# The last expert's rows placed by one-hot products, all other experts' rows gathered during its job

### What is the reference?

```python
def moe_ffn(x, norm_g, w_router, w_gate, w_up, w_down):
    h = rmsnorm(x, norm_g).reshape(-1, D_MODEL)          # 256 x 1024
    logits = (h @ w_router).astype(jnp.float32)          # 8 experts
    top_val, top_idx = lax.top_k(logits, TOP_K)          # TOP_K = 2
    gates = jax.nn.softmax(top_val, axis=-1)
    combine = jnp.sum(jax.nn.one_hot(top_idx, N_EXPERTS, dtype=jnp.float32)
                      * gates[..., None], axis=1)
    y = jnp.zeros(h.shape, jnp.float32)
    for e in range(N_EXPERTS):                           # w_gate[e], w_up[e]: 1024 x 3584; w_down[e]: 3584 x 1024
        y = y + combine[:, e:e + 1] * swiglu(h, w_gate[e], w_up[e], w_down[e]).astype(jnp.float32)
    return y.astype(x.dtype).reshape(x.shape)
# the trunk returns x + moe_ffn(x, ...)
```

### What does the change do?

Expert 7 is now always the last job, and further jobs of other experts come before it, so the job list is built by another formula. The first and the last job have bodies of their own outside the loop. The last job does not prepare a next one. Its output rows stay on the chip: they are split into a high and a low part, and one-hot matrices, made and transposed during job 0, place them on their tokens by eight products into PSUM; VectorE adds them with a gate summed over both choices. The four indirect gathers wait for all jobs but the last, and their additions to x stand in the last job's down products. Expert 7's slots in HBM hold zeros for them. The output is written in four quarters.

```diff
-        JOB_COUNT = 15
+        JOB_LAST = 15
         def job_loops(eng, body):
-            with eng.Fori(0, NE) as j:
+            body(Job(0), first=True)
+            eng.wait_ge(rt_done, 1)
+            n_last = eng.value_load(job_list[0:1, JOB_LAST:JOB_LAST + 1], min_val=NE - 1, max_val=NE + 2)
+            with eng.Fori(1, n_last) as j:
                 body(Job(j))
-            eng.wait_ge(rt_done, 1)
-            n_over = eng.value_load(job_list[0:1, JOB_COUNT:JOB_COUNT + 1], min_val=0, max_val=3)
-            with eng.If(n_over > 0):
-                with eng.Fori(0, n_over) as k:
-                    body(Job(k + NE), further=True)
+            body(Job(n_last), last=True)
...
-            sp.dma_start(y_slots[NE * P:].rearrange("(j p) d -> j p d", p=P), a["c_unused"][NE * P:].rearrange("(j p) d -> j p d", p=P)).then_inc(slots_cleared, 16)
+            sp.dma_start(y_slots[(NE - 1) * P:].rearrange("(j p) d -> j p d", p=P), a["c_unused"][(NE - 1) * P:].rearrange("(j p) d -> j p d", p=P)).then_inc(slots_cleared, 16)
...
+            def job_loads(job, first=False, last=False):
+                if first:
+                    expert = 0
+                elif last:
+                    expert = NE - 1
+                else:
+                    expert = sp.value_load(job_list[0:1, bass.ds(job.j, 1)], min_val=0, max_val=NE - 1)
                 gate_up_pair(job, expert, 2, 0)
                 with sp.Fori(0, 2) as i:
                     for c in range(1, 4):
                         for q in (0, 2):
                             gate_up_pair(job, expert, q, c, i * 3 + c, i)
-                sp.wait_ge(x_sent, 16 * 2 * NB)
-                sp.wait_ge(gather_mm, job.j + 1)
-                sp.dma_start(x_slot[:, :], x_slots[bass.ds((job.j + 1) * P, P), :]).then_inc(x_slot_in, 16)
+                if not last:
+                    sp.wait_ge(x_sent, 16 * 2 * NB)
+                    sp.wait_ge(gather_mm, job.j + 1)
+                    sp.dma_start(x_slot[:, :], x_slots[bass.ds((job.j + 1) * P, P), :]).then_inc(x_slot_in, 16)
                 for d in range(0, FE_KC // 2, 2):
                     load_expert_pair(job.down(d), a["down"][bass.ds(expert, 1), d:d + 2].rearrange("o s p n -> p (o s) n"))
-                after = Job(job.j + 1)
-                sp.wait_ge(rt_done, 1)
-                expert = sp.value_load(job_list[0:1, bass.ds(after.j, 1)], min_val=0, max_val=NE - 1)
-                gate_up_pair(after, expert, 0, 0)
+                if not last:
+                    after = Job(job.j + 1)
+                    sp.wait_ge(rt_done, 1)
+                    expert = sp.value_load(job_list[0:1, bass.ds(after.j, 1)], min_val=0, max_val=NE - 1)
+                    gate_up_pair(after, expert, 0, 0)
             job_loops(sp, job_loads)
-            for b in range(NB):
-                sp.wait_ge(sum_done, b + 1)
-                sp.dma_start(out[0, b * P:(b + 1) * P], x[:, b, :]).then_inc(out_done, 16)
-            sp.wait_ge(out_done, 16 * NB)
+            for c in range(2):
+                for b in range(NB):
+                    sp.wait_ge(sum_done, c * NB + b + 1)
+                    sp.dma_start(out[0, b * P:(b + 1) * P, c * 512:c * 512 + 512], x[:, b, c * 512:c * 512 + 512]).then_inc(out_done, 16)
+            sp.wait_ge(out_done, 16 * 2 * NB)
...
                         act_transposes((j + 1) * FE_CHUNKS)
-                        slot_transposes(j + 1)
+                        if not last:
+                            slot_transposes(j + 1)
+                    if first and d == 7:
+                        pe.wait_ge(last_pick, 1)
+                        for b in range(NB):
+                            ins = transpose(tb[:, 3, b * P:b * P + P], pick[:, b, :])
+                        ins.then_inc(last_pick_tr, 1)
                     if d == n_down - 2:
                         pe.wait_ge(et_lo, (j + 1) * FE_CHUNKS + 1)
                     expert_slab(job.down(d), aet_hi, aet_lo, 2 * d, 2, D, d == 0, d == n_down - 1, outs)
             job_loops(pe, job_products)
+            def place_rows(y, event, c):
+                pe.wait_ge(event, c + 1)
+                for b in range(NB):
+                    o = (acc, tb)[c][:, b, :]
+                    ins = nc.tensor.matmul(o, row_of[:, b, :], y[:, 4 * c:4 * c + 4, :].rearrange("p k t -> p (k t)"), start=y is xs_hi, stop=y is xs_lo)
+                    if y is xs_lo:
+                        ins.then_inc(placed, 1)
+            pe.wait_ge(row_of_done, 1)
+            place_rows(xs_hi, y_hi_done, 0)
+            place_rows(xs_lo, y_lo_done, 0)
+            place_rows(xs_hi, y_hi_done, 1)
+            place_rows(xs_lo, y_lo_done, 1)
...
+            def y_out(job, first):
                 j = job.j
                 wait_multiplied(act, job.down(FE_KC // 2 - 1))
-                act.wait_ge(y_sent, 16 * j)
+                if not first:
+                    act.wait_ge(y_sent, j * 16)
                 nc.scalar.copy(y_e[:, :], acc[:, 2:4, :].rearrange("p i n -> p (i n)")).then_inc(y_done, 1)
                 act.wait_ge(y_done, j + 1)
                 nc.scalar.dma_start(y_slots[bass.ds(j * P, P), :], y_e[:, :]).then_inc(y_sent, 16)
-            def job_rounding(job, further=False):
+            def job_rounding(job, first=False, last=False):
                 j = job.j
                 def chunk(c, first, i=0):
...
                     split_slot(job.down(d))
                     if d == 3:
                         act_out((j + 1) * FE_CHUNKS, slice(24, 28))
-                        gather_out(j + 1)
-                after = Job(j + 1)
-                for q in range(2):
-                    split_slot(after.gate_up(q, 0))
-                y_out(job)
+                        if not last:
+                            gather_out(j + 1)
+                if not last:
+                    after = Job(j + 1)
+                    for q in range(2):
+                        split_slot(after.gate_up(q, 0))
+                    y_out(job, first)
+                else:
+                    wait_multiplied(act, job.down(FE_KC // 2 - 1))
+                    for c in range(2):
+                        nc.scalar.copy(xs_hi[:, 4 * c:4 * c + 4, :], acc[:, 2 + c, :].rearrange("p (k t) -> p k t", t=P)).then_inc(y_hi_done, 1)
...
+            n_over = upto[:, NE - 1:NE]
+            expert_at = over[:, 5:7, :].rearrange("p i e -> p (i e)")
+            step(G.tensor_scalar(expert_at, iota[:, 0:16], n_over, None, ALU.subtract))
+            step(G.tensor_scalar(expert_at, expert_at, 0.0, None, ALU.max))
+            step(G.tensor_tensor(expert_at[:, 1:4], expert_at[:, 1:4], small[:, 40:43], ALU.add))
+            step(G.tensor_scalar(expert_at[:, JOB_LAST:JOB_LAST + 1], n_over, float(NE - 1), None, ALU.add))
+            G.tensor_copy(job_list[:, :], expert_at).then_inc(rt_done, 1)
...
+                expert, own_job = top_f[:, :, i:i + 1], slot_f[:, 4 * i + 2, :, 3:4]
+                step(G.tensor_scalar(own_job, expert, 0.5, None, ALU.is_gt))
+                step(G.tensor_scalar(own_job, own_job, n_over, None, ALU.mult))
+                step(G.tensor_tensor(own_job, own_job, expert, ALU.add))
                 step(G.tensor_tensor(own, hot[:, :, :], rank[:, :, :], ALU.mult))
                 total(place, own)
                 for b in range(NB):
                     step(G.tensor_tensor(more[:, b, :], hot[:, b, :], upto, ALU.mult))
                 total(job, more)
-                step(G.tensor_scalar(job, job, float(NE - 2), None, ALU.add))
-                step(G.tensor_tensor(job, job, expert, ALU.subtract))
+                step(G.tensor_scalar(job, job, -1.0, None, ALU.add))
+                step(G.tensor_tensor(job, job, own_job, ALU.subtract))
                 step(G.tensor_scalar(past, place, float(P) - 0.5, None, ALU.is_gt))
                 step(G.tensor_tensor(job, job, past, ALU.mult))
-                step(G.tensor_tensor(job, job, expert, ALU.add))
+                step(G.tensor_tensor(job, job, own_job, ALU.add))
...
-            n_over = pool.value_load(job_list[0:1, JOB_COUNT:JOB_COUNT + 1], min_val=0, max_val=3)
-            pool.wait_ge(y_sent, n_over * 16 + NE * 16)
+            n_last = pool.value_load(job_list[0:1, JOB_LAST:JOB_LAST + 1], min_val=NE - 1, max_val=NE + 2)
+            pool.wait_ge(y_sent, n_last * 16)
...
+            def last_rows():
+                for b in range(NB):
+                    ins = V.tensor_scalar(pick[:, b, :], iota[:, :], rank[:, b, NE - 1:NE], None, ALU.is_equal)
+                ins.then_inc(last_pick, 1)
+                step(V.tensor_tensor(gate2[:, :, 5:6], hot1[:, :, NE - 1:NE], gate2[:, :, 3:4], ALU.mult))
+                step(V.tensor_tensor(gate2[:, :, 6:7], hot2[:, :, NE - 1:NE], gate2[:, :, 4:5], ALU.mult))
+                settle()
+                step(V.tensor_tensor(gate2[:, :, 7:8], gate2[:, :, 5:6], gate2[:, :, 6:7], ALU.add))
+            def add_rows(b, i):
```

(62 more changed lines are left out.)

### Where does the old version spend its time?

One profiled execution on the slowest core, in us unless ns is written; L12 is line 12 of the kernel. 1 busy time (PEld: TensorE's weight loads), 2 busy tenths in 40 slices (PEclk: granted clock), 3 DMA queues, 4 the chain that ended last, 5 costly groups with the idle time before them and its releaser, 6 DMA issues.

```text
span 1658.8 us, 20567 instructions
## 1 busy us (share of the span) xinstructions
PE 1594.3 (96%) x7664; PEld 1327.9 (80%) x7664; DVE 1243.1 (75%) x1063; ACT 1083.7 (65%) x1005; POOL 39.4 (2%) x79
## 2 busy tenths in 40 slices
PE   7989999999899989899999999999999999999995
PEld 5879999778678867778888888888888888888884
DVE  5995446476457554589789898888898997997995
ACT  5555444455556555577777877877777877777773
POOL 0000000000000000610000000000000000000000
PEclk9999999999999999799999999999999999999998
DMA  7105565545465532499999999999999999999996
GB/s 304 66 1 167 177 211 212 203 175 209 171 235 200 194 109 95 168 395 391 374 364 387 379 388 376 368 391 365 369 398 380 364 390 364 373 387 367 383 378 228
DMA packets 67478, 475.05 MB, mean 286 GB/s; under 512 B 5475, under 2 KB 5987, under 8 KB 15844
## 3 DMA queue, kind: packets, MB, share of 16 engines
q1 hardware_dynamic: 63362, 465.23, 73.8%
q10 hardware_dynamic: 2914, 4.96, 0.8%
q0 software_dynamic: 1152, 4.19, 0.7%
HBM read 467.03 MB, written 15.73 MB: 291 GB/s over the span
## 4 chain that ended last, share of the span: by engine, by line
PE 83%; DVE 8%; ACT 3%; DMA 3%; issue 2%; ACTq 0%; POOLq 0%; POOL 0%; SPq 0%; DVEq 0%
PE acc L816 17%; PE acc L811 16%; PE acc L812 16%; PE acc L505 9%; PE acc L510 9%; PE acc L506 9%; PE tb L494 4%; DVE sb_conv_t L1398 4%; DVE sb_w_lo L1311 2%; ACT sb_w_hi L878 2%; DMA sb_raw<-in_gate_up 1%; PE acc L719 1%; PE tb L743 1%; DMA sb_raw<-in_down 1%; PE tb L745 1%
## 5 line engine op out<-in xcount | busy, mean ns | idle before, releaser
L1311 DVE TENSOR_TENSOR sb_w_lo<-sb_raw,sb_w_hi 128x2048 fp32r<-128x2048 f32 (+2 forms) x434 | 957.5, 2233 | 280.1 <-ACT sb_w_hi L878 279.2
L878 ACT CAST sb_w_hi<-sb_raw 128x2048 fp32r<-128x2048 f32 (+2 forms) x434 | 801.0, 1867 | 298.7 <-PE acc L510 118.6
L811 PE MATMUL acc<-sb_w_hi,sb_xs_hi 128*128 128x512 f32 x896 | 355.7, 397 | 3.7 <-DVE sb_xs_lo L1625 2.5
L812 PE MATMUL acc<-sb_w_hi,sb_xs_lo 128*128 128x512 f32 x896 | 350.2, 391 | 0.0
L505 PE MATMUL acc<-sb_w_hi,sb_xt_hi 128*128 128x512 f32 (+1 forms) x672 | 246.2, 368 | 1.4 <-DVE sb_xt_lo L1349 1.1
L506 PE MATMUL acc<-sb_w_hi,sb_xt_lo 128*128 128x512 f32 (+1 forms) x672 | 243.7, 364 | 0.0
L816 PE MATMUL acc<-sb_w_lo,sb_xs_hi 128*128 128x512 f32 x896 | 241.5, 391 | 1.7 <-DVE sb_w_lo L1311 1.7
L811 PEld LDWEIGHTS acc<-sb_w_hi,sb_xs_hi 128*128 128x128 f32 x896 | 168.8, 188 | 41.1 <-ACT sb_w_hi L878 4.5
L816 PEld LDWEIGHTS acc<-sb_w_lo,sb_xs_hi 128*128 128x128 f32 x896 | 166.9, 188 | 41.5 <-DVE sb_w_lo L1311 6.9
L812 PEld LDWEIGHTS acc<-sb_w_hi,sb_xs_lo 128*128 128x128 f32 x896 | 169.0, 189 | 33.9
L811 PE MATMUL acc<-sb_w_hi,sb_aet_hi 128*128 128x512 f32 x448 | 175.1, 391 | 0.0
(11 more groups left out here) (204 smaller groups left out, 1114.5 us busy)
## 6 DMA issues: line engine op xcount, KB each, us to landing
sb_raw<-in_gate_up SPq DMA_DIRECT2D x113, 2048.0 KB, 9.7
sb_raw<-in_down SPq DMA_DIRECT2D x56, 2048.0 KB, 9.8
sb_raw<-in_fixed SPq DMA_DIRECT2D x31, 2048.0 KB, 7.6
sb_raw<-in_fixed SPq DMA_DIRECT2D x16, 1376.0 KB, 6.0
sb_bias_t<-in_bias SPq DMA_DIRECT2D x16, 384.0 KB, 3.6
sb_x_slot<-x_slots SPq DMA_DIRECT2D x8, 512.0 KB, 10.5
y_slots<-sb_y_e ACTq DMA_DIRECT2D x8, 512.0 KB, 8.1
sb_raw<-in_fixed SPq DMA_DIRECT2D x2, 1024.0 KB, 8.5
```

What stands on the lines that cost most here:

```text
L811: nc.tensor.matmul(o, xh[:, k0 + kk, :], wh[:, kk, col], start=first and kk == 0, stop=False)
L812: nc.tensor.matmul(o, xl[:, k0 + kk, :], wh[:, kk, col], start=False, stop=False)
L878: nc.scalar.copy(w_hi[:, slab.ring, 0:n], raw[:, slab.raw, 0:n]).then_inc(hi_done, 1)
L1311: V.tensor_tensor(w_lo[:, slab.ring, 0:n], raw[:, slab.raw, 0:n], w_hi[:, slab.ring, 0:n].bitcast(f32), ALU.subtract).then_inc(lo_done, 1)
```

### How fast was the old version?

| | us |
|---|---|
| median of 3 (lowest, highest) | 1663.74 (1659.64, 1665.05) |
| the profiled execution, its own time | 1660.71 |
| its span in the trace | 1658.8 |
| PE busy / DVE busy / ACT busy | 1594.3 / 1243.1 / 1083.7 |
| POOL busy | 39.4 |
| granted TensorE clock, mean | 0.982 of full speed |
| HBM traffic | 467.03 MB read, 15.73 MB written |

### What was predicted before the run?

The prediction took TensorE to bound the expert stage, with a serial tail after its last product. Its terms, 12 + 0.7 - 1.3 - 0.7 = 10.7 us saved, gave 1653 us, range 1648 to 1658.

### What happened to the run time?

Change in run time: -1.1%.

| | before | after |
|---|---|---|
| median, us (lowest, highest) | 1664.03 (1659.64, 1665.05), 4 runs | 1644.82 (1642.75, 1648.27), 4 runs |
| the profiled execution's own time, us | 1660.71 | 1643.38 |
| its span, us | 1658.8 | 1641.5 |
| first expert product starts, us | 680.76 | 680.65 |
| last expert product starts, us | 1638.62 | 1633.91 |

The ratio is 0.989, 95% interval 0.9875 to 0.9905: 18 us faster (19.2 by the two medians), more than was forecast. The spans differ by 17.3 us. Of these, 12.5 lie behind the start of the last expert product and 4.6 between the first and the last one, where little was expected to change.

What follows compares the result with a forecast made beforehand.

Steps and rivals of the forecast that it cites:

- The tail: After the last expert product: store and gathers leave a serial tail of about 19.8 us, which gives 12 us.
- the placement products: In the tail: eight products, at most 0.21 us each since 43 took 9.19 us, mostly hide behind copies and remainders.
- Transposes of a next job's rows gone from the last job: In the last job: its transposes of a next job's rows go, about 1 us of TensorE.
- two new ones in job 0: In job 0: two placement transposes take back 0.3 us.
- The gathers in the weight stream: In the last job: gathers of 2 MB now meet the weight stream, charged 1.3 us.
- The 0.8 us that stood in one stretch behind the scatter of job 0: Early in job 0: TensorE lost 0.8 us beside a 2 MB scatter, the measure for the gathers' charge.
- Additions during the down products and unrolled bodies: In the last job's down products: four 1024-column VectorE additions, with the unrolled bodies, charged 0.7 us more.
- that inside the jobs only the last one changes: In the jobs: three changes inside the last job, two transposes in job 0, no term for the other jobs.
- net of 10.7 us: Whole kernel: tail 12, transposes 0.7, gathers -1.3, additions and unrolled bodies -0.7 give 10.7 us, hence 1653 us.

### Why the time fell by more than was predicted

The prediction was 1653 us with a range of 1648 to 1658; the median is 1644.82 us. It had the direction and the main cause, and missed a second one. The change is 18 us faster (ratio 0.989, interval 0.9875 to 0.9905; 19.2 us by the medians), by two causes. The first, 12.5 us of the 17.3 by which the profiled spans differ, is the tail: store, gathers and additions of the last job's rows stood one after the other behind the last expert product, and now only a split, eight products and four half additions do. The second, 6.2 us by the trace, is that ScalarE's two table loads per job left the job loop: 0.88 us in each of the seven jobs behind the first. What is left over, 1.5 us the other way, is the gathers' cost (2.3 us), weights that came late in one place or another, and small gains in the first and the last job.

- **The tail, predicted 12 us: right.** From the start of the last expert product to the end of the span it went from 20.17 to 7.63 us, 12.5 less. With the change whole but the table loads put back, the kernel was 12.8 us faster than before (ratio 0.9923, interval 0.9905 to 0.9942; 11.4 by the medians), which is this tail with all the smaller terms below. One reading inside the estimate was wrong without harm: the placement products were put at 0.21 us at most, from a stretch whose 43 products include shorter ones and gaps, and full ones start 0.23 us apart.
- **Transposes of a next job's rows gone from the last job, predicted 1 us, and 0.3 us for two new ones in job 0: right.** The last job's down products went from 39.20 us to 38.33 in the run without gathers, 0.87 less; job 0's went from 39.43 to 39.67, 0.24 more.
- **The gathers in the weight stream, predicted 1.3 us: 1.0 too little in the profiled execution.** The stretch up to the last job's first down product took 81.43 us, and 79.08 with the gathers left out: 2.35 us. The price is not fixed: in the kernels with two and with four table loads a job put back, the same gathers made weight slabs 2.0 and 0.45 us late. The 0.8 us that stood in one stretch behind the scatter of job 0 was taken as a measure, but two slabs there were 1.6 us late together, half of it beyond that stretch. By the times of whole runs the gathers' cost is not resolved (1643.92 without them, 1644.82 with).
- **Additions during the down products and unrolled bodies, predicted 0.7 us: 0.2 us at most.** With the additions in place, but without gathers, the down products were shorter by 0.87 us, and the transposes that left them had shown as 1.04 us of TensorE, which leaves 0.2 us for the additions; no run leaves only them out. The unrolled last body, without the gathers, reached its first down product in 79.08 us, just as the loop's jobs did.
- **The step that failed: that inside the jobs only the last one changes.** The forecast's net of 10.7 us has no term for the job loop. Its own terms sum to 10.8 us as measured (12.5 + 0.87 - 0.24 - 2.35), but in part by luck, as the tail gave 0.5 us more, the gathers cost 1.0 us more and the additions and unrolled bodies some 0.5 to 0.7 less than charged. What it lacked is what ScalarE does at the start of jobs 1 to 7. Up to their first down product, jobs 2 to 5 gained 0.87 to 0.91 us each, and the last one 0.89 once the gathers are left out. Job 1 gained 1.26, as 0.3 us of one late slab was gone too, and job 6 only 0.17, as weights that came late took back 1.0. Job 0 gained 0.78 us, but not from the loads: its first slabs took as long with them as without, and its gain is less lateness behind the scatter, a matter of timing. So the loads made 6.2 us, and without this term the range's low end, 1648, was 3 us too high.

How the loads left: before, the loop was entered with the table of Exp, used last in routing, and came round with that of Silu. So its body held a load ahead of its first rounding and one ahead of Silu, and both ran in all eight jobs. The rounding needs neither table: in the changed kernel it runs with Silu's, and with the loads put back it follows a load of Exp's. With job 0 peeled off, the loop is entered from a body that ended with Silu's table, and no load is left in it. One instruction shows that nothing else of the peeling shortened the jobs: a one-element Silu on ScalarE ahead of the loop of the old kernel took both loads out, and it was 5.3 us faster (ratio 0.9968, interval 0.9956 to 0.998; 4.1 by the medians), its undisturbed jobs at 118.5 us as in the changed kernel. And with the loads put back into the changed kernel its jobs took 119.4 us, as before. The Trainium skill, "ScalarE activation tables: per-element evaluation and per-set limits", section "Table sets in the compiler and the runtime", says that the compiler places the loads block by block; the old loop body, which loads a table for a plain cast, agrees.

Why two loads, 2.57 us together, cost a job only 0.88: ScalarE rounds slabs ahead of their use, into three buffers, and the difference, 1.7 us, is by this estimate what it may be late before a product waits. With four loads a job that was used up: TensorE idled 3.0 us in a job and its granted clock fell to 0.50, and the changed kernel took 1679.95 us, 35 us more.

The loads and their cost were both there to be read. ScalarE's groups in the kernel before list two rows of eight table loads, 1283 ns each, one of them at the line of a cast. TensorE's weight loads waited 16 times for a remainder and 8 times for a rounded slab in the expert stage, 11.4 us in all. The waits of the products alone (1.7 and 1.1 us in total) hid it.

### What carries over to other kernels?

Look at a loop's body for table loads before changing what surrounds the loop: the table with which it is entered and the one with which it comes round must be the same, and one tiny activation ahead of the loop settles it. When a stage is bound by an engine that shows as over 99% busy, compare the length of its repeated units rather than sum its waits; 0.88 us a job is invisible in shares and is 6 us in seven jobs. Then look slab by slab before all of a job's gain is put down to one cause: job 0's was another. And price a transfer that moves into a full stream by all the units behind it, in more than one trace: here gathers of 2 MB cost 2.3, 2.0 and 0.45 us in three kernels, and the scatter of 2 MB 1.6, 0.65 and nothing.

### What did the runs show of the hardware?

- A table load took 1.28 us in every run, and the next instruction began 0.02 us behind its end where it did not wait; a load and a one-element activation made 1.50 us when three of them followed each other. The Trainium skill, "ScalarE: Activation LUTs", section "What ACT_TABLE_LOAD costs", gives 1283 ns, which the traces show, and a drain of some 1380 ns beside it. At these places the traces show none, and the cost here goes by them: the 1.04 us of idle time ahead of a job's first load stands there without a load too, with 1.05 us.
- An idle stretch of 3.0 us was enough for TensorE's granted clock to be found at 0.50 (1.2 of 2.4 GHz) in the next 3 us, once in each of jobs 1 to 7, and a product then started every 0.43 us in place of 0.23. Waits of a weight load of up to 1.5 us, in the kernel with two table loads a job put back, left the clock at 1.00.
- With the weight stream at 98% of the DMA engines' time, a job's start was late by 0.9 to 1.8 us in one to three jobs of each profiled execution without table loads, and ScalarE's waits name the weights' landing. What decides which job is hit is open.
